# Two transformer blocks with an expert lookup: the tail from the second output projection on, by halves of the tokens

## The diff under test

From `wo2` on, each step is done for tokens 0 to 127 (`m = 0`) and then, a step behind, for tokens 128 to 255. Products that had 256 token columns as the moving operand (`xq`, expert query 0) get 128. Gains are applied by rows ahead of the turn, not by columns after it. The block `xkb` stands behind the value blocks `xv`, with the turn of the mixed rows in its middle. The row buffers are opened in another order, and expert query weights are loaded into other buffers.

```diff
-    ("xv", 2, 2), ("q2", 2, 2), ("k2", 2, 2), ("v2", 2, 2), ("gu", 2, 2), ("gv", 2, 2),
-    ("ga2", 4, 4), ("gb2", 4, 4), ("ma", 2, 4), ("gm", 2, 4), ("wo2", 4, 0), ("xkb", 1, 1), ("xq", 2, 2),
-    ("xo", 2, 0), ("pq", 8, 8),
+    ("xv", 2, 2), ("xkb", 1, 1), ("q2", 2, 2), ("k2", 2, 2), ("v2", 2, 2), ("gu", 2, 2), ("gv", 2, 2),
+    ("ga2", 4, 4), ("gb2", 4, 4), ("ma", 2, 4), ("gm", 2, 4), ("wo2", 4, 0), ("xq", 2, 4),
+    ("xo", 2, 0), ("pq", 8, 9),
...
-        OPENED = {n: (u, None) for n, u in enumerate((8, 9, 12, 13, 11, 14, 15))}
-        for n, j in ((7, 0), (8, 1), (9, 2), (18, 3)):
-            OPENED[n] = ((PQ0 + j) % 4, j)
-        for n, j in ((35, 4), (52, 5), (69, 6), (86, 7)):
-            OPENED[n] = (j, j)
-        OPENED[87] = (10, 7)
+        OPENED = {0: (8, None), 1: (11, None)}
+        for n, u in enumerate((1, 2, 5, 6, 12)):
+            OPENED[2 + n] = (u, XO_END)
+        for n, u, j in ((7, 0, 1), (8, 3, 0), (13, 14, 2), (20, 15, 3), (35, 7, 4), (52, 4, 5),
+                        (69, 9, 6), (86, 13, 7), (87, 10, 7)):
+            OPENED[n] = (u, query_end(j))
...
-            pe.wait_ge(rms_z, 2)
-            for j in range(4):
-                to_across("h2T", XN, j)
+            def turn_mixed():
+                pe.wait_ge(rms_z, 2)
+                for j in range(4):
+                    to_across("h2T", XN, j)
+
+            one("xkb", 0, opB, across, mid=turn_mixed)
...
+            def cross_query(m, j, mid=None):
...
+                            for n, (a, o) in enumerate(parts(w, opB)):
+                                mm = pe.matmul(bank(r)[:, c * P:(c + 1) * P], a[:, i, c * P:(c + 1) * P],
+                                               o[:, i, m * P:(m + 1) * P],
...
+            both_sides("wo2", opC, "m2")
+            side("wo2", opC, 1, 0)
+            side("wo2", opC, 1, 1, lambda: turn_side("h3T", 0, 0, 1))
+            cross_query(0, 0)
+
+            def turn_and_scores():
+                turn_side("h3T", 2, 1, 2)
+                cross_scores(0, 0)
+
+            cross_query(0, 1, turn_and_scores)
+            cross_query(1, 0, lambda: cross_scores(0, 1))
+
+            def turn_first():
+                cross_turn(0, 0)
+                cross_turn(0, 1)
+
+            cross_query(1, 1, turn_first)
+            cross_values(0)
+            cross_scores(1, 0)
+            cross_scores(1, 1)
+            cross_out(0)
+            cross_turn(1, 0)
+            cross_turn(1, 1)
+            cross_values(1)
+            turn_side("h4Ta", 0, 0, 3)
+            first_query(0)
...
+            first_scores(0)
+            cross_out(1)
+            turn_side("h4Tb", 0, 1, 4)
+            plain(1, 0)
+            plain(1, 1)
+            head_scores(1)
+            first_query(1)
+            first_scores(1)
...
+            sums(0, 0)
+            sums(0, 1)
+            plain(2, 0)
+            plain(2, 1)
+            head_scores(2)
...
             top_g(0)
             top_h(0)

+            residual_side("xo", 3, 1, 0)
+            residual_side("xo", 4, 1, 1)
+            gain_side(1, 1, 0)
+            mean_side(4, 1)
+            gain_side(1, 1, 1)
+            scale_side(4, 1)
+            rows_across("h4Tb", 1)
+
+            dot_rows(0, 0)
+            dot_rows(0, 1)
+            coefs(0, 0)
+            coefs(0, 1)
             top_a(1)
```

More of the change, by code:

```diff
@@ L263, in build @@
         H4 = unit("H4", 10, [P, DC, T])
-        PQW = [unit(f"PQW{s}", 4 + s, [P, DC, 256]) for s in range(4)]
+        PQW = {j: unit(f"PQW{j}", u, [P, DC, 256])
+               for j, u in ((2, 14), (3, 15), (4, 7), (5, 4), (6, 9), (7, 13))}
         QP = unit("QP", 20, [P, 2, T], off=6144)
@@ L366, in build @@
         m2_ready = sem("m2_ready")
+        half_done, xn_sq, xn_ms, xn_sd, xn_r, xn_dve, xn_act, xt_dve = (
+            sem("half_done"), sem("xn_sq"), sem("xn_ms"), sem("xn_sd"), sem("xn_r"), sem("xn_dve"),
+            sem("xn_act"), sem("xt_dve"))
         top_v, top_e, idx_ready = sem("top_v"), sem("top_e"), sem("idx_ready")
         row_in = {u: sem(f"row_in{u}") for u in R}
-        pq_in = [sem(f"pq_in{s}") for s in range(4)]
+        pq_in = {j: sem(f"pq_in{j}") for j in PQW}
         dot_done, gelu_done, coef_ready, dg_ready, up_done = (
@@ L460, in _, with load_query @@
             load(3, 3)
-            with sp.Fori(0, PQ0 // 4) as i:
+            with sp.Fori(0, BLOCK["xq"] // 4) as i:
                 for s in range(4):
                     load(i * 4 + (4 + s), s, i * 8 + half_end(s))
[L464 to L469, removed]
+            def load_query(j):
+                sp.dma_start(PQW[j][:, :, :].rearrange("p a b -> p (a b)"), weights[PQ0 + j]
+                             ).then_inc(pq_in[j], 16)
+            load(BLOCK["xq"] + 1, (BLOCK["xq"] + 1) % 4, half_end(BLOCK["wo2"] + 1))
+            sp.wait_ge(m2_ready, 4)
+            load_query(2)
+            load_query(3)
+            for j in range(2):
+                load(BLOCK["xo"] + j, (BLOCK["xo"] + j) % 4, half_end(BLOCK["wo2"] + 2 + j))
+            load_query(6)
+            load_query(7)
+            for j in range(2):
+                load(PQ0 + j, (PQ0 + j) % 4, half_end(BLOCK["xq"] + j))
+                load_query(4 + j)
             sp.wait_ge(fin_y, 1)
@@ L549, in plain, with first_query @@
                 mm.then_inc(gemm_done, 1)
+            def first_query(m):
+                r = RING["pq"] + 2 * m
+                w = query(0)
+                free_bank(r)
+                if m == 0:
+                    has_query(0)
+                for h in range(2):
+                    if m == 0:
+                        wait_aux(pe, "h4Ta", h)
+                    for c in range(2):
+                        for i in range(4 * h, 4 * h + 4):
+                            mm = pe.matmul(bank(r)[:, c * P:(c + 1) * P], w[:, i, c * P:(c + 1) * P],
+                                           H4[:, i, m * P:(m + 1) * P], start=(c == 0 and i == 0),
+                                           stop=(i == 7), skip_group_check=True)
+                    if m:
+                        mm.then_inc(gemm_done, 1)
+                if m == 0:
+                    mm.then_inc(half_done, 1)
             def wide_groups(stage, op, name=None, mid=None):
@@ L588, in free_aux @@
                 a = AUX[name] + j
-                if a >= 2 and not (name in TURNED and j >= 2):
+                if name == "h4Ta":
+                    wait_wide(pe, "xo", 2)
+                elif a >= 2 and not (name in TURNED and j >= 2):
                     pe.wait_ge(aux_drained[a % 2], a // 2)
@@ L860, in _ @@
                 halves("gm", j, GM, across, "gm")
[L861 to L876, removed]
@@ L877, in _, with side @@
-            wait_stage(pe, "xv", 2)
-            for n in range(2):
-                pe.wait_ge(att_p, 3 + n)
-                for h in (2 * n, 2 * n + 1):
+            def side(stage, op, g, m, mid=None):
+                nk = WBLOCKS[stage]
+                for k in range(nk):
+                    b = BLOCK[stage] + nk * g + k
+                    for h in range(2):
+                        if mid and k == nk - 1 and h == 1:
+                            mid()
+                        w = take(b % 4, half_end(b, h))
+                        for i in (2 * h, 2 * h + 1):
+                            for n, (a, o) in enumerate(parts(w, op)):
+                                mm = pe.matmul(psum[:, 4 + 2 * m + g, :], o[:, 4 * k + i, m * P:(m + 1) * P],
+                                               a[:, 2 * i:2 * i + 2, :].rearrange("p a b -> p (a b)"),
+                                               start=(k == 0 and i == 0 and n == 0),
+                                               stop=(k == nk - 1 and i == 3 and n == 2),
+                                               skip_group_check=True)
+                        if m:
+                            mm.then_inc(gemm_done, 1)
+                if m == 0:
+                    mm.then_inc(half_done, 1)
@@ new lines, in both_sides @@
+            def both_sides(stage, op, name):
+                nk = WBLOCKS[stage]
+                for k in range(nk):
+                    b = BLOCK[stage] + k
+                    for h in range(2):
+                        w = take(b % 4, half_end(b, h))
+                        has_lo(pe, name, 2 * k + h)
+                        for m in range(MT):
+                            for i in (2 * h, 2 * h + 1):
+                                for n, (a, o) in enumerate(parts(w, op)):
+                                    mm = pe.matmul(psum[:, 4 + 2 * m, :], o[:, 4 * k + i, m * P:(m + 1) * P],
+                                                   a[:, 2 * i:2 * i + 2, :].rearrange("p a b -> p (a b)"),
+                                                   start=(k == 0 and i == 0 and n == 0),
+                                                   stop=(k == nk - 1 and i == 3 and n == 2),
+                                                   skip_group_check=True)
```

(259 more changed lines are left out.)

217 lines of the change are left out of this document (126 added, 91 removed).

## The computation

```python
x = x + merged @ w_out                                  # second output projection
h, m = rmsnorm(x, norm_xa_g), rmsnorm(mem, norm_mem_g)
q = h @ w_q; k, v = split(m @ w_kv)                     # 4 heads of 128, 256 memory tokens
x = x + (softmax(q k^T * 128**-0.5) v) @ w_o            # cross attention
h = rmsnorm(x, norm_ffn_g)
q = h @ w_q_peer                                        # 8 heads, 2 halves of 128
s = q . subkeys                                         # 128 keys for each half
# top 16 of each half, top 16 of the 256 sums -> 16 expert rows e for each token and head
a = gelu(h . w_down[e]);  y = sum(g * a * w_up[e])      # g = softmax of the 16 sums
x = rmsnorm(x + y, final_g)
```

## Where the time went without the edit

| what | value |
|---|---|
| median of 3 runs | 1400.3 us (1399.87 to 1401.05) |
| the profiled execution, its own time | 1401.3 us |
| its span in the trace | 1399.6 us |
| TensorE busy | 1224.3 us (87%) |
| VectorE busy | 834.9 us (60%) |
| ScalarE, GpSimd busy | 513.1 us, 813.2 us |
| gather queue (software_dynamic) | 268.45 MB of 396.19 MB |
| first gather issued | 735.25 us |

### One profiled run, no edit

The page is one execution under the profiler, slowest core; times in us unless marked ns, Lnnn a source line. Parts: engine busy times, 40 slices in busy tenths (PEclk is TensorE's granted clock), DMA queues, the critical chain, the costliest instruction groups (busy, mean ns, idle before and its releaser), DMA issues.

```text
span 1399.6 us, 17138 instructions
## 1 busy us (share of the span) xinstructions
PE 1224.3 (87%) x6220; PEld 882.1 (63%) x6220; DVE 834.9 (60%) x1597; ACT 513.1 (37%) x937; POOL 813.2 (58%) x466
## 2 busy tenths in 40 slices
PE   7999999979999999999888888898888777778775
PEld 7889999879988899997774444443333223223332
DVE  6843757576610363144247766678777777777655
ACT  4733226445543346635431222223212222221312
POOL 6796556869989778768305444445544545444530
PEclk9999999999999999999998999999999999999999
DMA  7544236535565644445359999999999999999994
GB/s 267 181 151 151 91 101 235 180 117 184 181 235 181 222 142 154 171 160 186 111 210 381 420 419 421 419 420 419 420 419 421 418 421 419 420 420 420 420 419 194
DMA packets 55640, 396.19 MB, mean 283 GB/s; under 512 B 6288, under 2 KB 6288, under 8 KB 8208
## 3 DMA queue, kind: packets, MB, share of 16 engines
q0 software_dynamic: 36864, 268.45, 46.3%
q1 hardware_dynamic: 17136, 119.43, 23.9%
q10 hardware_dynamic: 1568, 7.34, 1.5%
HBM read 394.15 MB, written 1.05 MB: 282 GB/s over the span
## 4 chain that ended last, share of the span: by engine, by line
PE 52%; DMA 24%; DVE 12%; ACT 5%; issue 4%; POOL 3%; ACTq 0%; SPq 0%; DVEq 0%; POOLq 0%
DMA R<-experts,IDX 23%; PE ps L497 22%; PE ps L565 10%; PE ps L924 9%; DVE JUNK L1890 3%; PE ps L546 3%; POOL w_lo L2024 2%; PE ps L509 2%; ACT DIAG L1264 1%; PE ps L672 1%; PE ps L660 1%; DVE opC_lo L1326 1%; PE ps L598 1%; ACT w_hi L955 1%; DMA XF<-xT 1%
## 5 line engine op out<-in xcount | busy, mean ns | idle before, releaser
L2024 POOL TENSOR_TENSOR w_lo<-raw,w_hi 128x1024 fp32r<-128x1024 f32 x205 | 517.8, 2556 | 162.9 <-ACT w_hi L955 162.7
L924 PE MATMUL ps<-R,DIAG 128*128 128x512 f32 x1020 | 486.0, 624 | 123.4 <-ACT DIAG L1264 122.9
L2056 POOL DMA_INDIRECT R<-experts,IDX x256 | 294.1, 1149 | 379.7 <-PE ps L924 299.1
L924 PEld LDWEIGHTS ps<-R,DIAG 128*128 128x128 f32 x1020 | 192.1, 196 | 408.5 <-ACT DIAG L1264 206.7
L1890 DVE CUSTOM_DVE_ANT_0 JUNK<-R,XN 128x1024 f32<-128x1024 f32 x256 | 313.5, 1224 | 118.4 <-DMA R<-experts,IDX 114.6
L955 ACT ACTIVATE w_hi<-raw 128x1024 fp32r<-128x1024 f32 x206 | 205.7, 1050 | 82.5 <-DMA raw<-weights 80.1
L497 PE MATMUL ps<-opC_lo,w_hi 128*128 128x256 f32 x544 | 155.9, 287 | 6.1 <-DVE opC_lo L1326 4.1
L497 PE MATMUL ps<-opC_hi,w_lo 128*128 128x256 f32 x544 | 154.6, 284 | 0.0
L497 PE MATMUL ps<-opC_hi,w_hi 128*128 128x256 f32 x544 | 154.6, 284 | 0.0
L1264 ACT ACTIVATE DIAG<-con,coef 128x128 f32<-128x128 f32 x255 | 88.6, 394 | 122.6 <-DVE coef L1900 122.6
L1256 ACT ACTIVATE act_d<-dots 128x2 f32<-128x2 f32 (+1 forms) x130 | 26.4, 203 | 285.8 <-DVE dots L1890 285.8
(11 more groups left out here) (331 smaller groups left out, 1802.4 us busy)
## 6 DMA issues: line engine op xcount, KB each, us to landing
raw<-weights SPq DMA_DIRECT2D x106, 1024.0 KB, 4.8
PQW<-weights SPq DMA_DIRECT2D x4, 1024.0 KB, 9.9
R<-experts,IDX POOLq DMA_INDIRECT x256, 31.0
LNR<-rows ACTq DMA_DIRECT2D x3, 1024.0 KB, 6.9
XF<-xT SPq DMA_DIRECT2D x2, 512.0 KB, 6.2
raw<-weights SPq DMA_DIRECT2D x2, 512.0 KB, 6.7
MEM<-mem ACTq DMA_DIRECT2D x1, 1024.0 KB, 7.6
XR<-x ACTq DMA_DIRECT2D x1, 1024.0 KB, 6.5
```

Of the source, the lines that this page charges most:

```text
L924: mm = pe.matmul(psum[:, 4 + 2 * m + n, :], DIAG[:, k, :], rows_[:, D + n * 512:D + (n + 1) * 512], start=(it % 8 == 0 and k == 0), stop=True,
L2024: pool.tensor_tensor(w_lo[s][:, ks, :], raw[s][:, ks, :], w_hi[s][:, ks, :], ALU.subtract).then_inc(lo_ready, 1)
L2056: pool.indirect_dma_start(out=R[u][:, :], out_offset=None, in_=experts, in_offset=bass.IndirectOffsetOnAxis(ap=IDX[:, it, k:k + 1], axis=0 ...
```

## Forecast, written ahead of the run

DMA engines, full from 736 us, make the end follow the first gather; dependences and TensorE together limit the 96 us before. 1400.3 - 21 + 4.5 gives near 1384 us, range 1370 to 1402 us.

## Timing with the edit

The edit hardly moved the run time (-0.41%).

The changed kernel takes 1394.62 us, the median of 6 runs (1393.80 to 1396.09), against 1400.55 us of the kernel before in the same series. The ratio is 0.9959, with a 95% interval of 0.9946 to 0.9972: 5.9 us faster, where 16 were forecast. The profiled execution took 1394.21 us, with a span of 1391.8 us in the trace.

The account below looks back on a forecast made before the run.

Parts of the forecast that it names:

- the sign: Whole kernel: forecast faster than before, with chances 0.79 for faster, 0.09 for within 0.2%, 0.12 for slower.
- the moved key block: Where the key block now stands, ahead of the first gather: about 1.5 us given back, partly in an idle gap.
- The thin queue: Behind the first gather: about 3 us given back, only seven row buffers open until remaining token side, two queries, first sums run.
- The half block: Half of the moved key block: 3.3 us, partly in an idle gap, within the 1.5 us given back.
- The halves themselves: Chain from 642.7 us, only tokens 0 to 127 before the first gather: issued near 714 us, 21 to 22 us earlier.
- the second output projection: Start of the new chain, at 642.7 us: loses its last quarter, 3.5 us of 13.9.
- The way to no gain: 128-column fp32r products at 0.23 us each: 192 take 21 us more, time 1404 us; no separate chance, slower overall 0.12.

## Review

### Why the prediction had the sign right and the gain nearly three times too high

The forecast was 1384 us, a gain of 16 us; measured were 1394.6 us, a gain of 5.9. It said that the end follows the first gather, that doing tokens 0 to 127 first starts it 21 to 22 us earlier, and that 4.5 us are given back: 1.5 by the moved key block, 3 by a thin gather queue.

**The main cause of the small gain.** The first gather came 15.4 us earlier (719.85 us for 735.25), but the DMA engines, which were full from the first gather on before, then lost 8.7 us more than before: in the 90 us behind the first gather they moved less than at 420 GB/s by what takes 11.4 us at that rate, against 2.7 us before. Gathers waited for buffers, and buffers came free late because of work that the kernel before had done before its first sums (they began at 749.1 us; queries 1 and 2 were done at 741.1 us, and most of the top-16 search of head 1 too). In the changed kernel query 1 and half of query 0 stand between the first gather and the first sums, and query 2 on TensorE and the search of head 1 on VectorE stand among the first sums and dot products, with ScalarE's copies in between; query 3 stands among them in both kernels. With three quarters of query products 2 and 3 and most of that search left out, the loss fell to 3.9 us and the time from the first gather to the end from 672.0 to 665.1 us in the fastest of four runs, where the kernel before has 664.3; the median time was 1388.3 us, 6.3 us below the changed kernel.

**The thin queue (forecast 3 us, measured 8.7) is the step that failed most.** The forecast counted an earlier first gather as worth its whole time, since the DMA engines are full behind it, but for 3 us that it put down to the seven open buffers. With both pieces of work left out and the same seven buffers the DMA engines were full from 30 us behind the first gather on, and by then had lost only 1 us or so more than in the kernel before. Few buffers matter here because they come back late, and because queries that open others now run behind the first gather: the kernel before issued ten gathers without a wait for a buffer, the changed one seven. The 3 us was worked out from no row; what had to be counted was which engine's work moved behind the first gather. The two traces show it on TensorE, busy 20.00 of 20 us from 760 to 780 us in the changed kernel against 17.87 of 20 before. The query products alone do not explain it: with them alone cut, the 11.4 us fell only to 8.7, as TensorE then waited 6.13 us for ScalarE. Whether the search alone would is open, as it was not left out by itself. Moving the work on TensorE alone does not help either: with sums put ahead of query 2 and all the work kept, the loss was 11.7 us. There ScalarE idled 9.44 us for query 2, and an activation whose dot products were done at 759.9 us ran at 769.2. The Trainium skill's page "PSUM — Partial Sum Buffer", section "Engine vs sequencer instructions", says that the queues of ScalarE, VectorE and GpSimd are strictly first in, first out; the trace agrees with that 9.44 us, in which the next activation stood behind a copy that could not start.

**The opening order.** One buffer, free only behind query 3, was promised to gather 20, while two others were free already. Giving it to gather 22, and nothing else, took the 11.4 us to 8.6 and the span from 1391.8 to 1388.8 us. The forecast did not see this part of the 8.7 us.

**The moved key block (forecast 1.5 us, measured 5.0).** The forecast let half of the block fall into an idle gap. Moved alone in the kernel before, it made the first gather 5.0 us later and the kernel 0.52% slower. It could not start in the gap: TensorE waited 3.5 us for ScalarE to copy a value block out of the PSUM bank. With that copy put earlier the first gather came 3.5 us sooner, at 716.3 us, which leaves 1.5 of the 5.0 by difference. The half block, forecast at 3.3 us, is 2.9 by the 5.75 us that the block's 48 matmuls take in the kernel before.

**The halves themselves (forecast 21 to 22 us).** With the 5.0 us of the key block added to the 15.4, the halves brought the first gather 20.4 us forward, by difference and not by a run of their own. The size held, partly by luck. The forecast priced the second output projection by the 60 of its 96 matmuls that stood on the chain, so the quarter that falls away (24 matmuls at 0.23 us) is 5.5 us and not 3.5; against it TensorE waited 2.0 us in that projection for weights that GpSimd had still to split.

**The way to no gain did not happen.** The rival was that 128-column fp32r products cost 0.23 us each. They took 0.111 us, close to the 0.12 us forecast.

**One more loss in the trace.** In the changed kernel TensorE sits idle 8 us or so ahead of 723.9 us, since the norm of tokens 128 to 255 stands behind the search of head 0 in VectorE's program. Its clock then falls (busy time by stretch of the changed kernel):

```profile
720.00:725.00 5.00, 1.11 (x6) 1.14 (x7) 3.47 (x7) 2.31 (x6) 4.09 (x4) 0.50 0.65 223
725.00:730.00 5.00, 5.00 (x16) 3.93 (x16) 2.98 (x4) 0.60 (x1) 3.83 (x4) 0.58 0.98 388
```

Query 1, which opens the eighth buffer, runs partly at the lower of the two levels, 1.2 GHz: 8.8 us, where query 2 takes 7.1 us at 2.4 GHz. The Trainium skill's page "TensorE: Matmul & The Clock Gate", section "What's actually happening", says that the throttled clock is the default and that activity releases it; the granted 0.50, behind an idle stretch, agrees. What this loss is worth in the end no run here shows.

### What to carry to other kernels

When a stage behind is limited by DMA, an earlier start of its first transfer is worth its time only if the engines that hand the buffers back have no more to do behind that start than they had: list what each engine did in the shadow of the first transfers, and see where the change puts it. Follow a buffer's return through every engine's program order, since one copy ahead of one activation can hold what another engine has ready. A block moved into an idle gap fills it only if its bank and weights are ready in the gap.

### What the runs showed of the hardware

Half the moving columns hardly shorten an fp32r matmul here: 0.111 us with 128 columns (48 in 5.31 us), against 0.12 us between the starts of 256-column matmuls in the kernel before. To split a product by tokens where the weights are the stationary operand nearly doubles its TensorE time here; where the tokens are (the second output projection, 0.23 us for 512 columns in both kernels), it costs nothing for each matmul.
